# The last attention with the weights scaled by their gates before they are turned, and the attended values produced in turned form

**Trace summary.** One profiled execution on the slowest core, in us unless ns is written; L12 is line 12 of the kernel. 1 busy time (PEld: TensorE's weight loads), 2 busy tenths in 40 slices (PEclk: granted clock), 3 DMA queues, 4 the chain that ended last, 5 costly groups with the idle time before them and its releaser, 6 DMA issues.

```text
span 1616.0 us, 21201 instructions
## 1 busy us (share of the span) xinstructions
PE 1600.5 (99%) x8796; PEld 1375.2 (85%) x8796; DVE 1033.2 (64%) x1223; ACT 802.4 (50%) x1091; POOL 36.8 (2%) x53
## 2 busy tenths in 40 slices
PE   8999999999999999999999999999999999999999
PEld 6888898877888888888899888889888887888887
DVE  5666556887766747666457666557666557766662
ACT  5555254765355534554344555446555445555551
POOL 0000000000000000000000000001000011000000
PEclk9999999999999999999999999999999999999999
DMA  9665574435476546555464665557565551056652
GB/s 289 186 228 184 170 261 137 144 117 176 141 224 212 218 147 217 183 198 201 162 219 156 204 191 196 196 173 247 168 193 200 187 195 53 11 172 195 197 182 78
DMA packets 226559, 291.21 MB, mean 180 GB/s; under 512 B 10596, under 2 KB 203808, under 8 KB 226336
## 3 DMA queue, kind: packets, MB, share of 16 engines
q1 hardware_dynamic: 226464, 289.87, 54.6%
HBM read 288.78 MB, written 1.05 MB: 179 GB/s over the span
## 4 chain that ended last, share of the span: by engine, by line
PE 91%; DVE 5%; ACT 2%; SPq 1%; issue 1%; DMA 1%; POOL 0%; DVEq 0%
PE bank L2003 24%; PE bank L2008 12%; PE bank L1813 9%; PE bank L1818 9%; PE bank L1822 9%; PE bank L1901 5%; PE bank L1888 5%; PE bank L1893 5%; PE bank L1862 2%; PE bank L1869 2%; DVE w_lo L1125 2%; PE bank L1864 2%; PE bank L2380 1%; PE bank L1789 1%; DMA raw<-in_ffn_w_up_dram 1%
## 5 line engine op out<-in xcount | busy, mean ns | idle before, releaser
L1125 DVE TENSOR_TENSOR w_lo<-raw,w_hi 128x2048 fp32r<-128x2048 f32 (+1 forms) x267 | 599.7, 2271 | 172.9 <-ACT w_hi L710 171.9
L710 ACT ACTIVATE w_hi<-raw 128x2048 fp32r<-128x2048 f32 (+1 forms) x267 | 506.6, 1904 | 167.4 <-DMA raw<-in_ffn_w_down_dram 93.4
L2003 PE MATMUL bank<-xT,w_hi 128*128 128x512 f32 x1664 | 397.3, 391 | 0.0
L2003 PEld LDWEIGHTS bank<-xT,w_hi 128*128 128x128 f32 x1664 | 306.1, 188 | 59.5
L2008 PEld LDWEIGHTS bank<-xT,w_lo 128*128 128x128 f32 x1664 | 213.3, 191 | 8.1
L2008 PE MATMUL bank<-xT,w_lo 128*128 128x256 f32 x1664 | 215.9, 283 | 0.0
L1072 ACT ACTIVATE silu<-bank 128x256 f32<-128x256 f32 x104 | 34.2, 381 | 215.9 <-PE bank L2008 215.9
L1818 PE MATMUL bank<-w_hi,hT_lo 128*128 128x512 f32 x528 | 134.9, 390 | 0.0
L1813 PE MATMUL bank<-w_hi,hT_hi 128*128 128x512 f32 x528 | 133.8, 389 | 0.0
L1822 PE MATMUL bank<-w_lo,hT_hi 128*128 128x512 f32 x528 | 133.7, 389 | 0.0
L1888 PE MATMUL bank<-w_hi,xT 128*128 128x512 f32 (+2 forms) x456 | 119.3, 392 | 0.0
(11 more groups left out here) (290 smaller groups left out, 1584.3 us busy)
## 6 DMA issues: line engine op xcount, KB each, us to landing
raw<-in_ffn_w_gate_up_dram SPq DMA_DIRECT2D x176, 512.0 KB, 4.8
raw<-in_ffn_w_down_dram SPq DMA_DIRECT2D x132, 512.0 KB, 4.0
raw<-in_w_in_dram SPq DMA_DIRECT2D x44, 512.0 KB, 4.9
raw<-in_ffn_w_gate_dram SPq DMA_DIRECT2D x43, 512.0 KB, 4.0
raw<-in_ffn_w_up_dram SPq DMA_DIRECT2D x43, 512.0 KB, 5.0
raw<-in_conv_w_in_dram SPq DMA_DIRECT2D x24, 512.0 KB, 4.6
raw<-in_kv_w_dram SPq DMA_DIRECT2D x12, 512.0 KB, 4.2
raw<-in_w_out_dram SPq DMA_DIRECT2D x8, 512.0 KB, 3.9
```

The costliest lines, as they stand in the source:

```text
L710: nc.scalar.activation(w_hi[:, slot, 0:width], raw[:, slot, 0:width], ACT.Copy).then_inc(high_ready, 1)
L1125: nc.vector.tensor_tensor(w_lo[:, slot, 0:width], raw[:, slot, 0:width], w_hi[:, slot, 0:width].bitcast(F32), ALU.subtract).then_inc(low_r ...
L2003: nc.tensor.matmul(o[:], hi[:, c, at], x, start=kh == 0 and c == 0, stop=False, skip_group_check=True)
```

**Timings so far.**

| what | value |
| --- | --- |
| median of 3 runs | 1619.47 us (1617.98 to 1620.32) |
| time of the profiled execution | 1619.05 us |
| its span | 1616.0 us |
| TensorE busy | 1600.5 us (99%) |
| VectorE busy | 1033.2 us (64%) |
| ScalarE busy | 802.4 us (50%) |
| DMA, 16 engines | 54.6% |

**Computes.**

```python
def _nsa(x, w_qg, q_norm, w_o, k_cmp, v_cmp, k_sel, v_sel, k_win, v_win):
    ...
    proj = x @ w_qg
    q = _rmsnorm(proj[..., :N_HEADS * HEAD_DIM_2].reshape(b, s, N_HEADS, HEAD_DIM_2), q_norm)
    gate = jax.nn.sigmoid(proj[..., N_HEADS * HEAD_DIM_2:].astype(jnp.float32))
    ...
        p_cmp = _softmax_f32(logits, valid) * valid
        o_cmp = jnp.einsum("bghtn,bgnd->bghtd", p_cmp.astype(v_cmp.dtype), v_cmp)
    ...
        p_sel = _softmax_f32(logits, smask)
        o_sel = jnp.einsum("bghtk,bgtkd->bghtd", p_sel.astype(vs.dtype), vs)
    ...
        p_win = _softmax_f32(logits, wmask)
        o_win = jnp.einsum("bghtk,bgkd->bghtd", p_win.astype(vw.dtype), vw)
        out = gc[..., 0:1] * o_cmp + gc[..., 1:2] * o_sel + gc[..., 2:3] * o_win
        return out.astype(qc.dtype)
    ...
    return o @ w_o
```

**Modification.** The scores carry the opposite sign (queries scaled by a negative factor, the mask of the other sign), so the row minima serve as the bias of the exponentials without a negation. Minima, exponentials, scaling and turning go bank by bank, with a semaphore count for each bank, and the heads lie in the banks in another order. Gate over sum is multiplied into the weights on VectorE before they are turned, where before it was multiplied into the result; GpSimd copies the gates into the order that this wants. The products with the values have the values as the stationary operand and the weights of up to 256 tokens as the moving one, so the result comes with features on the partitions, and all three branches add up in one bank. The additions to `z_sb` and the transposes of it go away; each finished chunk is copied into `xT_hi` and `xT_lo`. The output projection opens with parts of its first two slabs, and the last unit's turning and products stand between those parts.

```diff
-        SCORES = [[3, 4, 5], [0, 1, 2]]
...
+        SCORES = [[4, 2, 3], [5, 0, 1]]
+        CMP_TURNED = 7
+        HEADS_AT = [[(1, 0), (1, 3)], [(1, 1), (0, 0), (0, 1)], [(1, 2), (0, 2), (0, 3)]]
+        FIRST_AT = [0, 2, 5, 8]
+        SCORE_ORDER = [(1, 0), (1, 2), (1, 1), (1, 3), (0, 0), (0, 2), (0, 1), (0, 3)]
+        TURNED_FROM = [[0, 1, 3, 2], [3, 0, 1, 2], [3, 2, 0, 1]]
+        TURNED_AT = [1, 0, 2]
+        def score_place(tt, i):
+            b = [(tt, i) in at for at in HEADS_AT].index(True)
+            k = HEADS_AT[b].index((tt, i))
+            if b == 0:
+                return b, slice(k * S, (k + 1) * S)
+            return b, slice(0, S) if k == 0 else slice(S + (k - 1) * P, S + k * P)
...
-        SCORE_ORDER = [(0, 0), (1, 2), (0, 1), (1, 3), (0, 2), (1, 0), (0, 3), (1, 1)]
...
+                    pool.wait_ge(branch_gates, 1)
+                    for b in range(3):
+                        for k, (tt, i) in enumerate(HEADS_AT[b]):
+                            src = branch_gate[:, tt, :].rearrange("p (q g e r c) -> p q e c g r", q=2, g=2, e=2, r=2, c=3)
+                            to = unit_gate[:, :, FIRST_AT[b] + k].rearrange("p (q e c) -> p q e c", q=2, e=2)
+                            ins = pool.tensor_copy(to, src[:, :, :, 1:3, i // 2, i % 2])
+                    ins.then_inc(unit_gates, 1)
...
-                    def exponentials(w):
...
+                    def exponentials(w, banks=range(3)):
+                        for b in banks:
+                            act.wait_ge(sel_least, 3 * w + b + 1)
+                            if w >= 2:
+                                act.wait_ge(selT_psum, 3 * (w - 1))
+                                act.wait_ge(sel_weighed, 3 * (w - 1))
+                            for k, head in enumerate(HEADS_AT[b]):
+                                at, c = score_place(*head)[1], FIRST_AT[b] + k
+                                ins = nc.scalar.activation(sel_p[:, w % 2, b, at], bank[SCORES[w % 2][b]][:, at], ACT.Exp, scale=-1.0,
+                                                           bias=sel_max[:, w % 2, c:c + 1], accum_out=sel_sum[:, w % 2, c:c + 1])
+                            ins.then_inc(sel_exped, 1)
+                    def turned_weights(w):
                         if w >= 2:
                             act.wait_ge(sel_out, w - 1)
                         for b in range(2):
-                            ins = nc.scalar.activation(sel_pT[:, w % 2, b, :], bank[SCORES[w % 2][b]][:], ACT.Copy)
-                        ins.then_inc(selT_act, 1)
+                            act.wait_ge(selT_psum, 3 * w + b + 1)
+                            nc.scalar.activation(sel_pT[:, w % 2, TURNED_AT[b], :], bank[SCORES[w % 2][b]][:], ACT.Copy).then_inc(selT_act, 1)
...
+                    def attended_chunks(i):
+                        k = 4 * (i // 2) + i % 2
+                        act.wait_ge(xT_psum, 4 * (inputs_before(n) + 1) + i + 1)
+                        nc.scalar.activation(xT_hi[:, k:k + 3:2, :], bank[6 + i % 2][:].rearrange("p (g m) -> p g m", g=2), ACT.Copy)\
+                            .then_inc(xT_high, 1)
...
+                    for w in range(2, UNITS):
+                        if w + 1 < UNITS:
+                            exponentials(w + 1, range(0, 1))
+                        turned_weights(w)
+                        if w == 2:
+                            compressed_weights(0)
                         if w == 3:
+                            compressed_weights(1)
+                        if w + 1 < UNITS:
+                            exponentials(w + 1, range(1, 3))
+                        if w == 2:
                             split_to(s0 + 7)
-                        transposed_weights(w)
-                    evacuate_input(inputs_before(n) + 1, HALVES_FIRST)
+                        if w >= 3 and w != 5:
+                            attended_chunks({3: 0, 4: 1, 6: 2, 7: 3}[w])
...
-                    def row_maxima(w):
...
+                    def row_minima(w, banks=range(3)):
+                        for b in banks:
+                            dve.wait_ge(sel_scored, 3 * w + b + 1)
+                            if w >= 2:
+                                dve.wait_ge(sel_exped, 3 * (w - 1))
+                            src, c = bank[SCORES[w % 2][b]], FIRST_AT[b]
+                            if b == 0:
+                                ins = nc.vector.tensor_reduce(sel_max[:, w % 2, 0:2], src[:].rearrange("p (r m) -> p r m", r=2), AX.X, ALU.min)
+                            else:
+                                nc.vector.tensor_reduce(sel_max[:, w % 2, c:c + 1], src[:, 0:S], AX.X, ALU.min)
+                                ins = nc.vector.tensor_reduce(sel_max[:, w % 2, c + 1:c + 3], src[:, S:2 * S].rearrange("p (r m) -> p r m", r=2),
+                                                              AX.X, ALU.min)
+                            ins.then_inc(sel_least, 1)
+                    def turned_weights(w):
+                        dve.wait_ge(selT_psum, 3 * w + 3)
                         if w >= 2:
                             dve.wait_ge(sel_out, w - 1)
-                        nc.vector.tensor_copy(sel_pT[:, w % 2, 2, :], bank[SCORES[w % 2][2]][:]).then_inc(selT_dve, 1)
...
+                        nc.vector.tensor_copy(sel_pT[:, w % 2, TURNED_AT[2], :], bank[SCORES[w % 2][2]][:]).then_inc(selT_dve, 1)
+                    def weigh(w, banks=range(3)):
+                        for b in banks:
+                            at = slice(FIRST_AT[b], FIRST_AT[b + 1])
+                            dve.wait_ge(sel_exped, 3 * w + b + 1)
+                            dve.wait_ge(unit_gates, 1)
+                            step(nc.vector.reciprocal(sel_coef[:, w % 2, at], sel_sum[:, w % 2, at]))
+                            nc.vector.tensor_tensor(sel_coef[:, w % 2, at], sel_coef[:, w % 2, at], unit_gate[:, w, at], ALU.mult).then_inc(sel_weighed, 1)
+                            dve.wait_ge(sel_weighed, 3 * w + b + 1)
+                            for k, head in enumerate(HEADS_AT[b]):
+                                p, c = sel_p[:, w % 2, b, score_place(*head)[1]], FIRST_AT[b] + k
+                                ins = nc.vector.tensor_scalar(p, p, sel_coef[:, w % 2, c:c + 1], None, ALU.mult)
+                            ins.then_inc(sel_scaled, 1)
+                    def attended_chunks(i):
+                        k = 4 * (i // 2) + i % 2
+                        dve.wait_ge(xT_high, 4 * (inputs_before(n) + 1) + i + 1)
+                        nc.vector.tensor_tensor(xT_lo[:, k:k + 3:2, :], bank[6 + i % 2][:].rearrange("p (g m) -> p g m", g=2),
+                                                xT_hi[:, k:k + 3:2, :].bitcast(F32), ALU.subtract).then_inc(xT_ready, 1)
+                    row_minima(0)
...
                     dve.wait_ge(cmp_masks, 1)
                     masked(0)
-                    row_maxima(2)
-                    transposed_weights(1)
+                    row_minima(2)
+                    weigh(1)
                     masked(1)
+                    turned_weights(1)
                     dve.wait_ge(cmp_masked, 2)
                     step(nc.vector.tensor_reduce(top, cmp_l, AX.X, ALU.max))
                     nc.vector.tensor_tensor(cmp_l, cmp_l, per_head(top), ALU.subtract).then_inc(cmp_shifted, 1)
-                    weigh(1)
-                    add_unit(0)
+                    weigh(2)
+                    row_minima(3)
                     dve.wait_ge(cmp_exped, 1)
                     step(nc.vector.tensor_reduce(total, cmp_l, AX.X, ALU.add))
                     step(nc.vector.reciprocal(total, total))
...
                     step(nc.vector.tensor_tensor(total, total, gate, ALU.mult))
                     step(nc.vector.tensor_tensor(cmp_l, cmp_l, per_query(cmp_valid), ALU.mult))
                     nc.vector.tensor_tensor(cmp_p[:, :, :, 0:16], cmp_l, per_head(total), ALU.mult).then_inc(cmp_weighted, 1)
-                    row_maxima(3)
...
+                    turned_weights(2)
+                    weigh(3)
+                    row_minima(4)
                     for w in range(3, UNITS):
-                        if w == UNITS - 1:
...
+                        turned_weights(w)
+                        if w + 1 < UNITS:
+                            weigh(w + 1, range(0, 1))
                         if w <= 5:
                             split_to(s0 + w + 2)
-                        if w + 2 < UNITS:
-                            row_maxima(w + 2)
-                    evacuate_input(inputs_before(n) + 1, HALVES_FIRST[0:2])
-                    add_unit(UNITS - 1)
-                    evacuate_input(inputs_before(n) + 1, HALVES_FIRST[2:4], 2)
+                        if w != 5:
+                            attended_chunks({3: 0, 4: 1, 6: 2, 7: 3}[w])
+                        if w + 1 < UNITS:
+                            weigh(w + 1, range(1, 2))
+                            if w + 2 < UNITS:
```

(151 more changed lines are left out.)

85 lines of the change are left out of this document (15 added, 70 removed).

**Estimate beforehand.** TensorE and VectorE were taken to share the limit, VectorE pacing the units from mid-attention. Costs of 14 us at the front and in the paced units, less about 9 us back, gave 5 us slower: 1624.5 us, range 1616.5 to 1630 us.

**Outcome.** Slower: a run takes 0.73% more time than it did.

The changed kernel takes 1630.91 us (median of 4 runs, 1628.55 to 1632.35) against 1618.72 us for the kernel before: 12.2 us slower, ratio 1.0073, 95% interval 1.0056 to 1.0091. TensorE's granted clock, in parts of its full speed and as the mean over the span, was 0.994, 0.991, 0.993 and 0.992 in the four runs, so 10 to 15 us of clock were missing in each.

What follows compares the result with a forecast made beforehand.

Steps and rivals of the forecast that it cites:

- The direction: Whole kernel: 5 us slower, with chances of slower 0.60, same 0.22, faster 0.18.
- 5 us at the front: Start of the attention: first transposes wait for gates, their GpSimd copies and the scalings, put at 4 to 6 us.
- 9 us in the units paced by VectorE: Attention from its middle on: the paced stretch of three units grows by roughly 9 us.
- 9 us of lighter work: Value products and tail: lighter products and a last unit hidden behind the projection give about 9 us back.
- VectorE's work per unit: Each attention unit: reciprocals, small products and eight scalings take 3.0 us in place of 0.4 us.
- three times 1.4 us a unit: Paced units: VectorE gains about 1.4 us of work per unit net, two more reductions included.
- two chunks of 0.7 us: Paced units: two of the four attended chunks, 0.7 us each, now also stand between the units.
- The products did become lighter: Products with the values: nine instead of twelve take perhaps 2.0 us per unit instead of 2.8 us.
- the last unit hides behind the projection's opening: Tail: the last unit hides behind the projection's first six pieces of 0.91 us, 5.5 us.

**Why the prediction was wrong.**

The main cause: the scalings of the weights by gate over sum stand between the exponentials and the turning of the weights, so TensorE waits for them, and behind the waits its granted clock falls to half. With the same scalings done on VectorE but out of that chain the kernel takes 1620.0 us instead of 1630.9 us, so the place costs 10.9 us. It is paid mostly in clock: between the profiled executions of these two kernels, 7.0 us apart, TensorE's waits differ by 1.0 us (13.9 and 12.9 us) and the missing clock by 6.9 us (10.3 and 3.4 us). With the scalings left out altogether it takes 1611.2 us, so VectorE's load costs 8.8 us more, mostly in waits, which fall to 4.6 us there. Without the scalings the rest of the change would have been a gain of 6.9 us on 1618.1 us.

- **The direction held, the size did not.** The prediction said 5 us slower, at most 1630 us; it came out 12.2 us slower, at 1630.91 us. Its sum was 5 us at the front and 9 us in the units paced by VectorE, less 9 us of lighter work.
- **The front was priced as idle time alone; this step failed.** The prediction gave the first turnings, which now wait for gates and scalings, 4 to 6 us, and a lower clock behind that wait nothing. The idle time was as said: two gaps of 2.58 us. (They were not due to the gates: GpSimd's copies of them ended at 1346.0 us, and VectorE, busy with the row minima of the next unit, came to the first scalings at 1347.2 us.) But the granted clock, 1.00 in this stretch of the kernel before, fell behind them to 0.50, the lower of its two levels (1.2 of 2.4 GHz): for some 3 us behind the first and 10 us behind the second, through the turnings, the compressed scores and the first products, with 3.24 instead of 1.53 us for twelve turnings. It fell once more, for some 7 us, behind a gap of 2.46 us ahead of the compressed products, which the prediction did not name; with the scalings left out that gap is there as well, 2.8 us, and 1.7 us of clock go with it. From the scores of unit 1 to the minima of unit 4 the kernel before takes 27.8 us (1343.76 to 1371.60 us), the changed one 36.4 us (1343.23 to 1379.58 us), 8.5 us more. With the scalings left out this stretch takes 23.3 us, so they cost 13.0 us in it.
- **That the clock is a cost of its own was shown, not only argued.** In the kernel before, holding the first two turnings, with two gaps of 2.50 us and no other work, cost 13.6 us, while TensorE's waits rose by 3.0 us and 27 us ran at half clock. In the changed kernel, products with a zero operand in the gaps gave 6.5 us back although the turnings still waited for the scalings. Two of the four executions of that run had a granted clock of 1.000 over the whole span; they took 1623.4 and 1624.1 us. So of the 12.2 us some 7 us are clock, and 5 to 6 us stay at full clock, unless the filling products themselves delay something. (Scaling the first two units ahead of the next minima gave 6.8 us, but took idle time away as well, and does not tell the two apart.)
- **The pace of the units was right in kind and too large in size.** VectorE's work per unit came as summed: 0.62, 0.74 and 0.74 us for the scalings of the three banks, a good 3.1 us with reciprocals and small products, where 3.0 us had been said. But the prediction let three units grow by 9 us, and its own terms do not add up to that: three times 1.4 us a unit and two chunks of 0.7 us make 5.6 us. From the minima of unit 4 to those of unit 7 it was 22.8 us before (1371.60 to 1394.39 us) and 26.9 us after, 4.1 us more. With the gaps filled it was 24.0 us, and with the scalings out of the chain 24.0 us as well, so 2.9 us of the 4.1 us went with the lost clock. VectorE's load weighs elsewhere: with the scalings out of the chain the stretch from the scores of unit 1 to the minima of unit 4 takes 31.0 us, without them 23.3 us, so most of what it costs stands at the front.
- **Most of the 9 us back were there, but the scalings ate them.** The products did become lighter, even more than estimated (2.8 to 1.46 us a unit, not 2.0), and the last unit hides behind the projection's opening. With the scalings left out this shows as the gain of 6.9 us, with 4.5 us in the stretch up to the minima of unit 4. With them in, the waits and the lower clock take more than TensorE saves there. Only the end keeps a gain: from the minima of unit 7 to the end of the opening, its 5.5 us of projection taken off, the changed kernel takes 10.5 us; the kernel before took 12.0 us from there to the projection's start, the 0.87 us of transposes inside the projection counted in. 1.5 us came back.
- **The sum again, from the traces:** +8.5 at the front (13.0 for the scalings, 4.5 back), +4.1 in the paced units, -1.5 at the end, -0.5 for an earlier start: +10.6 us, against 10.8 us between the profiled spans.

**What to carry to other kernels.**

Work that moves from behind a chain into it is priced by the gap that it opens on TensorE, and the gap by what TensorE runs at after it: look at the granted clock in narrow windows. A mean of 0.994 looks like full speed, and is 9.8 us of a span of 1626.8 us. Where the multiplication has to stand there, order the other engine so that it comes ahead of work that nobody waits for yet; that exchange alone gave 6.8 us of 12.2 us here. And a lighter product counts only in stretches in which TensorE sets the pace: here the 6.9 us of lighter work showed when nothing waited for the scalings, and 1.5 us of it when the turnings did.

**What the hardware showed that was not expected.**

The clock fell to 0.50 behind gaps of 2.46, 2.50 and 2.58 us, and once behind 1.54 us with a pause of 0.41 us after it. The length of the gap alone does not decide it: in the profile of the kernel before it stayed at 1.00 behind the longest gap of 1.6 us, and where the scalings went to an unused place it fell behind gaps of 2.23 and 3.54 us and not behind those of 2.17 and 2.64 us. With only the first two units freed it fell at 1395 us behind pauses of 0.69 and 1.00 us (2.61 us for the products of 1.53 us); the changed kernel has the same pauses between 1398 and 1401 us and kept 1.00 there. What else decides it stays open. It could stay low through work without a gap: from 1361 to 1377 us in the kernel before with its first two turnings held, while TensorE ran turnings, 64-column products and small score products one behind the other. The Trainium skill, page "TensorE: Matmul & The Clock Gate", section "HAM oscillation — how this bites in real kernels", tells of waits between tiles that put the engine back to its lower rate, so that the next tile starts cold; the trace agrees, with 0.50 behind the gaps of 2.58 us.

The products with 64 stationary columns, alternating between the two halves of the partitions, took 1.46 us for nine, where twelve with 128 stationary columns took 2.8 us. The Trainium skill, page "TensorEngine Tiling (Array Packing)", section "When to Use Tiling", names a stationary side of at most 64 columns as the case for column tiling; the 1.46 us agree with products that partly run side by side, but no run here took them apart.
